# Expert retrieval of a two-block transformer: where the pieces of the next search stand in VectorE's program

**Profile.** How to read it: one execution, slowest core, us unless ns; L and a number is a source line. 1 busy time by engine, 2 the same in 40 slices (tenths; PEclk the granted TensorE clock), 3 DMA queues, 4 the chain that set the end, 5 groups by cost and what they waited for, 6 DMA issues and landing times.

```text
span 3383.9 us, 30582 instructions
## 1 busy us (share of the span) xinstructions
PE 2367.8 (70%) x9831; PEld 1541.1 (46%) x9831; DVE 1768.1 (52%) x3782; ACT 702.8 (21%) x1328; POOL 1118.7 (33%) x1103
## 2 busy tenths in 40 slices
PE   6997999989799899833455533389985554333555
PEld 3454778875598677621222211156765222111222
DVE  2343657663376221467565677522126656776654
ACT  1241334332233143110011110112601111100111
POOL 2000000000000000056666666730004666666675
PEclk9998999989799899966777766789998777667777
DMA  8251675632143522489999899953235999999997
GB/s 250 83 192 50 255 292 215 203 137 100 50 175 125 192 100 77 147 304 353 342 346 336 325 333 342 391 191 103 97 124 192 348 330 332 333 351 347 344 333 284
DMA packets 263140, 797.54 MB, mean 236 GB/s; under 512 B 20793, under 2 KB 23065, under 8 KB 262976
## 3 DMA queue, kind: packets, MB, share of 16 engines
q0 software_dynamic: 151264, 542.69, 43.9%
q1 hardware_dynamic: 110736, 250.62, 20.5%
q10 hardware_dynamic: 976, 2.22, 0.2%
HBM read 793.60 MB, written 1.84 MB: 235 GB/s over the span
## 4 chain that ended last, share of the span: by engine, by line
PE 56%; DVE 22%; POOL 7%; issue 7%; DMA 5%; DVEq 2%; ACT 1%; ACTq 0%; POOLq 0%
PE bank L585 24%; PE bank L1031 10%; PE bank L813 8%; POOL big L524 7%; DVE hT L1816 7%; PE bank L830 7%; DVE xn L1816 7%; DMA big<-in_expert_u,picks 2%; DVEq L1311 1%; DMA big<-in_expert_v,picks 1%; PE bank L605 1%; PE bank L726 1%; DMA ring<-in_w_ff 1%; DVE ring L1759 1%; DVE xn L1338 1%
## 5 line engine op out<-in xcount | busy, mean ns | idle before, releaser
L1031 PE MATMUL bank<-big,hT 128*128 128x512 f32 x1536 | 697.7, 617 | 857.4 <-ACT hT L1300 857.4
L1031 PEld LDWEIGHTS bank<-big,hT 128*128 128x128 f32 x1536 | 303.6, 199 | 1251.5 <-ACT hT L1300 878.9
L524 POOL DMA_INDIRECT big<-in_expert_u,picks x512 | 543.7, 1062 | 832.6 <-DVE picks L1803 617.4
L524 POOL DMA_INDIRECT big<-in_expert_v,picks x512 | 532.3, 1040 | 315.5 <-issue 147.6
L1848 DVE SCALAR_TENSOR_TENSOR xn<-big,dots,xn 128x1024 f32<-128x1024 f32 x128 | 165.2, 1290 | 486.1 <-DMA big<-in_expert_v,picks 481.6
L585 PE MATMUL bank<-hT,ring 128*128 128x256 f32 x1792 | 406.3, 385 | 6.9 <-ACT hT L1209 3.1
L585 PEld LDWEIGHTS bank<-hT,ring 128*128 128x128 f32 x1792 | 341.1, 193 | 54.1 <-issue 8.5
L1816 DVE CUSTOM_DVE_ANT_0 xn<-big,gate 128x1024 f32<-128x1024 f32 x256 | 313.8, 1226 | 83.9 <-DMA big<-in_expert_u,picks 53.9
L1816 DVE CUSTOM_DVE_ANT_0 hT<-big,gate 128x1024 f32<-128x1024 f32 x256 | 313.1, 1223 | 22.6 <-DMA big<-in_expert_u,picks 15.8
L1581 DVE TENSOR_TENSOR w_lo<-ring,w_hi 128x1024 fp32r<-128x1024 f32 x192 | 233.7, 1222 | 147.2 <-ACT w_hi L1201 145.9
L585 PE MATMUL bank<-ring,hT 128*128 128x512 f32 (+1 forms) x736 | 294.7, 560 | 8.0 <-DVE hT L1395 4.4
(11 more groups left out here) (257 smaller groups left out, 2710.2 us busy)
## 6 DMA issues: line engine op xcount, KB each, us to landing
ring<-in_w_ff SPq DMA_DIRECT2D x48, 2048.0 KB, 7.6
ring<-in_w_in SPq DMA_DIRECT2D x26, 2048.0 KB, 8.9
ring<-in_w_mod SPq DMA_DIRECT2D x24, 2048.0 KB, 11.6
ring<-in_w_out SPq DMA_DIRECT2D x8, 2048.0 KB, 7.7
ring<-in_w_query SPq DMA_DIRECT2D x8, 2048.0 KB, 11.3
big<-in_expert_u,picks POOLq DMA_INDIRECT x512, 6.3
big<-in_expert_v,picks POOLq DMA_INDIRECT x512, 6.2
ring<-in_w_diff_o SPq DMA_DIRECT2D x2, 2048.0 KB, 7.5
```

The lines of the kernel that those rows point to most:

```text
L524: pool.indirect_dma_start(out=expert[s], out_offset=None, in_=tables[v], in_offset=bass.IndirectOffsetOnAxis(ap=picks[:, t, k:k + 1], axis=0),
L1031: last = nc.tensor.matmul(outs[half][:, :], diag[:, n, :], expert[j][:, half * CH:(half + 1) * CH], start=False, stop=False, skip_group_ch ...
```

**Old kernel.**

- time, median of 3 runs: 3376.49 us
- profiled execution: 3385.86 us, span 3383.9 us
- mean granted TensorE clock: 0.848
- busy: PE, DVE, ACT, POOL: 70%, 52%, 21%, 33%
- dot products, L1816, 512: 313.8 + 313.1 us busy, 1.22 us each; idle before them 83.9 + 22.6 us
- value rows of VectorE, L1848, 128: 165.2 us busy, 1.29 us each; idle before them 486.1 us, 481.6 us of it ended by a gather of `expert_v`
- value rows of TensorE, L1031, 1536 matmuls: 697.7 us busy
- gathers, L524, 512 + 512: 543.7 + 532.3 us busy on GpSimd; 6.3 and 6.2 us from issue to landing
- DMA: 797.54 MB, 236 GB/s over the span

**Reference program.**

```python
def peer_ffn(h, w_query, sub_keys, expert_u, expert_v):
    t = h.reshape(T, D)                                    # T = 256, D = 1024
    q = (t @ w_query).reshape(T, PEER_HEADS, 2, PEER_HALF) # 8 heads
    s = jnp.einsum('thpd,pnd->thpn', q, sub_keys)          # 128 scores per half
    top_s, top_i = lax.top_k(s, PEER_TOPK)                 # 16 of each half
    cand_s = top_s[:, :, 0, :, None] + top_s[:, :, 1, None, :]
    cand_i = top_i[:, :, 0, :, None] * N_KEYS + top_i[:, :, 1, None, :]
    best_s, best_pos = lax.top_k(cand_s, PEER_TOPK)        # 16 of 256
    experts = jnp.take_along_axis(cand_i, best_pos, axis=-1)  # 128 per token
    gates = jax.nn.softmax(best_s, axis=-1)
    ...
        act = jax.nn.gelu(jnp.einsum('td,ted->te', tb, expert_u[eb]), approximate=False)
        return jnp.einsum('te,ted->td', gb * act, expert_v[eb])
```

**Patch.** Two calls that run a piece of the search are taken out: the one between the dot products and the one behind the normalization of the gates. The call behind each value row of VectorE stays, so the six pieces now follow value rows 1 to 6 of the eight, and `picks` is written after the sixth. Nothing else changes.

```diff
                         if j % 2:
                             flush()
-                        if r % 8 == 4:
-                            next(parts, None)
                     flush().then_inc(S["dotted"], 1)
 
                     dve.wait_ge(S["gate_e"], me.at(stage + 1, "gate_e"))
...
                     flush()
                     v.tensor_tensor(gt, gt, spread(rr[:, 0:2], 2, 16), ALU.mult)
                     flush()
-                    next(parts, None)
                     if c == 0:
```

**Effect.** Faster: a run takes 4.8% less time than it did.

The changed kernel takes 3214.63 us (median of 4 runs, 3210.31 to 3223.59) where the kernel before takes 3377.94 us (median of 4, 3376.47 to 3379.47). The ratio is 0.952, with a 95% interval of 0.9499 to 0.9541: 163 us less. The prediction was 3271 us, in a range of 3250 to 3300. The direction was right, the size was not.

What follows compares the result with a forecast made beforehand. VectorE and the gathers were taken to set the pace in turns; twelve full stages at 7.9 us (95 us) plus two first ones at 5 us give 105 us off 3376.5, so 3271 us, range 3250 to 3300.

Steps and rivals of the forecast that it cites:

- VectorE sets the pace of the dot section, and the gathers wait for it: Dot products with search pieces: they fill 58.4 us up to the first value row; gathers wait for VectorE to free rows.
- The pieces find room between the value rows: Value rows, 40.4 us: VectorE mostly idles between them, so pieces moved there fit, the rows some 5.5 us apart.
- The last stage of a layer, 90.9 us long, shows what is left without pieces: Last stage, without search: 90.9 us against 98.8 us with pieces, so 7.9 us saved per full stage.
- The gathers then set the pace: Stage without pieces: DMA engines busy 0.98 at 358 GB/s, so the removed pieces' time beyond 7.9 us becomes waiting for gathers.
- the first stages: First stage of each of two layers: starts with an empty pipeline and gives perhaps 5 us.
- The late picks hold back nothing, or about a microsecond: Stage end: picks handed over at about 3353.4, GpSimd still issuing gathers until 3354.78 + 0.94; at most about a microsecond lost.
- way to the other side: Stage ends: late picks empty the gather queue, refill some 8 us in 14 stages, about 3390 us; slower by over 0.2%: 0.03.

Runs made afterwards that it cites:

- the filler: Changed kernel plus two extra dot products from the token tile after dot products 4, 12, 20 and 28 of the 14 stages with pieces; 3346.12 us.

**Why the direction was right and the size wrong.**

**The main cause.** A stage of the retrieval has two sections: the 32 dot products (the dot section), in which VectorE is busy nearly all the time, and the value rows (the value section), in which TensorE is. The four search pieces stood in VectorE's section and lengthened it: it was 53.2 us with them and 42.5 us without, in the mean of the 12 full stages, those that are neither first nor last of a layer. While VectorE ran a piece it freed no gathered row, and GpSimd could issue no gather into it: GpSimd's waits for rows freed by VectorE or TensorE were 114.5 + 82.1 us before and 27.0 us after, 170 us less. In TensorE's section, of some 44 us, VectorE was busy for only about 14 us; with the pieces there it is busy for 26 us and the section is no longer than before. The fifth piece stood ahead of the product that TensorE's section waits for and added 1.5 us. Together that is 12.2 us per full stage, and 162 us with the first and last stages of the two layers, where the medians differ by 163. With two plain dot products put at each of the four old places instead of the pieces, the search left between the value rows, the kernel took 3346.1 us; with the four pieces put back 3356.8 us.

**VectorE sets the pace of the dot section, and the gathers wait for it.** Right. GpSimd's waits for dot products were 114.5 us before and none after.

**The pieces find room between the value rows.** Right. VectorE's idle time ahead of value rows fell from 486.1 to 284.1 us, and the mean section did not grow (45.6 us before, 44.1 after).

**The last stage of a layer, 90.9 us long, shows what is left without pieces, so a full stage saves 98.8 - 90.9 = 7.9 us.** This is the step that failed. It was one sample, the second layer's, of one run, and it fell into a stretch of slow gathers (368 to 373 GB/s in its dot section, which lasted 45.5 us). The same stage, with the same gathers and no piece in it, took 85.8 us in the changed kernel, with a dot section of 40.6 us, and 85.2 to 86.7 us in the kernels with the filler, with the four pieces put back and with one piece put behind the gates. The saving per full stage was 12.2 us and not 7.9; 12 x 4.3 = 52 us of the 58 us missed (163 against 105). The rest are the first stages, 12.7 us instead of 10 together, and the last ones, 3.5 us that were not in the sum.

**The gathers then set the pace, since the DMA engines are busy 0.98 of the time at 358 GB/s.** Half right. In the last stage of the kernel before, GpSimd waited only 0.6 us for rows (the rest of its idle time is the 0.3 us between two gathers), so the issue of the gathers did set the pace there. What was wrong is to take that pace for a constant. In the changed kernel's fast stretches the share is 1.03 at 410 GB/s: the DMA engines are called busy either way, but move 10 to 15% more. A dot section without pieces takes 40.7 to 41.1 us in eight of the 12 full stages, which is also VectorE's own time (32 x 1.25 us and a little), and such a stage 83.9 to 87.2 us. In the other four the gathers are slow, the dot sections take 45.3 to 46.6 us and the stages 88.1 to 90.6, and there the gathers alone set the pace: GpSimd issues them with no wait for rows above 0.3 us.

In the fast stages of the changed kernel the two are nearly level. The 64 gathers of a stage at no less than 1.25 us each are 80 us, and in the stage from 2669 to 2752 us GpSimd waited for TensorE 1.8 us in all:

```profile
POOL big L524 <- issue: 19.0, 62, 0.4
POOL big L524 <- PE bank L1031: 1.8, 1, 1.8
POOL big L524 <- DVE picks L1803: 0.3, 1, 0.3
```

Yet there is no slack on VectorE's side either. With one piece of 3.2 us put back ahead of TensorE's section a full stage became 3.3 us longer, and GpSimd's waits for rows of TensorE rose from 27.0 to 66.5 us.

The Trainium skill, in "DMA: Bandwidth & Descriptors", section Specifications, puts the ceiling of the fabric at 435 GB/s and the limit of the memory for one core at about 358 GB/s, and its section on measured bandwidth adds that with one core of a pair streaming 425 GB/s were measured. The 410 GB/s of the fast stretches lie between the 358 and the two higher figures, and the slow stretches, at 358 to 373, at and just above the lower one. The 410 are no ceiling shown by a run: a gather of 128 rows brings 524288 bytes, and one every 1.28 us, the rhythm in which GpSimd issued them in the fast stretches, makes 408 GB/s.

**The late picks hold back nothing, or about a microsecond.** Right, and the room was about what the forecast had read, 3355.7 - 3353.4 = 2.3 us. In the third stage of the second layer the picks were written at 2743.1 us and the first gather of the next stage went out at 2746.0; over all 14 stages the room was 1.5 to 4.0 us. With all pieces two value rows later, so that the picks came after the eighth, the kernel took 3393.5 us, and a full stage 13.6 us more than in the changed kernel. The forecast's way to the other side, an empty gather queue at each stage's end, thus exists, but two value rows later than it was placed. It put the refill at some 8 us a stage; the 13.6 us are 7.2 us until the first row is there and 6.5 us in the dot products that follow, which find nothing fetched ahead. That its total of 3390 us lies so near is luck: the refill and the gain were both put too low, by nearly as much (8 for 13.6 us a stage, 7.9 for 12.2).

**A faster clock of TensorE, which the forecast did not name, is no part of it.** The mean granted clock rose from 0.848 to 0.869, but TensorE's value rows took 697.7 us before and 700.3 after. The rise fits the dot sections, in which TensorE has next to nothing to do and the granted clock is near 0.5 (1.2 GHz), having become shorter: in the third stage of the second layer 53.1 us at 0.55 before and 40.8 us at 0.53 after.

**What to carry to other kernels.**

Where two engines take turns, work that either section could hold belongs in the one whose pace another engine sets, and the check is the idle time of the working engine in that section (here 486 us ahead of value rows, against 107 us ahead of dot products). After such a move the next limit is close: here GpSimd issues gathers for 80 us of a stage of 84 to 87, so taking still more out of VectorE's section should gain a few microseconds per stage at most; that is an estimate, no run tried it. Work that delivers something for the next round may go late, up to the moment at which its consumer would stand still: here picks after the sixth row of eight held back nothing, picks after the eighth cost all of the gain; the seventh was not tried. And a stage that seems to show the floor should be compared with a second sample of its rate before it enters a sum: a DMA share near 1 doesn't say that the rate is the highest there is. In the kernel before it was 0.95 in the dot section of the third stage of the second layer, where the engines moved 364 GB/s and GpSimd waited 5.1 us for VectorE to free rows; in the changed kernel it was 1.03 at 409 GB/s.

**What the runs showed of the hardware that was not expected.**

The same kind of gathers, with all 16 DMA engines busy, runs at two rates. In the dot sections of the changed kernel, in windows of 20 us, where only GpSimd's queue moves data to speak of (98.1% of the engines' time in the window at 362 GB/s):

```profile
2600.00:2620.00 20.00, 0.00 (x0) 0.00 (x0) 18.99 (x31) 0.00 (x0) 15.41 (x16) 0.50 1.03 410
2860.00:2880.00 20.00, 0.00 (x0) 0.00 (x0) 18.89 (x33) 0.12 (x1) 15.12 (x17) 0.50 1.03 410
2940.00:2960.00 20.00, 0.00 (x0) 0.00 (x0) 16.31 (x29) 0.00 (x0) 15.49 (x14) 0.50 0.98 362
3020.00:3040.00 20.00, 0.00 (x0) 0.00 (x0) 16.64 (x27) 0.00 (x0) 15.90 (x14) 0.50 0.97 359
```

At 410 GB/s VectorE is busy 18.9 to 19.0 of 20 us and these dot sections last 40.7 and 41.0 us; at 360 it is busy 16.3 to 16.6 us and they last 45.3 and 46.6 us. GpSimd issues a gather every 1.28 to 1.30 us in the fast ones and every 1.40 to 1.48 us in the slow ones, without a wait for rows in either. It isn't the rows that are gathered: the dot section of the last stage had 368 to 373 GB/s in one run and 409 to 410 in others, with the same picks. What switches the rate was not found. The Trainium skill's section on measured bandwidth in "DMA: Bandwidth & Descriptors" says that with both cores of a memory domain streaming each gets about 358 GB/s; no run here shows whether another core was at work.

The rows of POOL tell the issue of a gather and not its transfer: 0.94 us each, while landing takes 6.2 to 6.5 us in the median. The Trainium skill says so in "Perfetto Trace Analysis", section DMA Instruction — SWDGE (GPSIMD): the end that the profiler reports for a DMA of GpSimd is the end of descriptor generation. The trace agrees.
